# Another calendar for the sample group's attention inside a decoder-trunk kernel: where its cache loads, scores and values stand

## The chip, the cores and the metric

The kernel runs on the 8 cores of one Trainium2 chip, one program for all. Each core works on its own batch element of the prompt group (2048 tokens) and on 16 of the 128 sequences of the sample group (one token each). The metric is the device time in microseconds of the slowest core.

## What is computed

One layer of a hybrid decoder trunk; the lines that matter here are these:

```
x = x + cross_attn(rmsnorm(x, g_attn), mk, mv, w_q, w_o)
h = rmsnorm(x, g_ffn)
x = x + (jax.nn.silu(h @ w_gate) * (h @ w_up)) @ w_down

def cross_attn(h, k, v, w_q, w_o):            # 4 heads of 256, 256 memory tokens
    q = (h @ w_q).reshape(B, L, MEM_HEADS, MEM_HEAD_DIM)
    s = jnp.einsum('blhd,bmhd->bhlm', q, k).astype(jnp.float32) / math.sqrt(MEM_HEAD_DIM)
    p = jax.nn.softmax(s, axis=-1).astype(v.dtype)
    o = jnp.einsum('bhlm,bmhd->blhd', p, v).reshape(B, L, D_MODEL)
    return o @ w_o
```

Ahead of it a mixer (pooling and a convolution) is computed with its own projections. The prompt group shares one memory per core. Each of the 16 samples has a K cache and a V cache of its own (`ck`, `cv`), and every byte of them is used once.

## The kernel before

One hand-written program per engine: TensorE (PE), ScalarE (ACT), VectorE (DVE), GpSimd (POOL) and SyncE (SP). Every engine runs its own list in order and waits on semaphores. `S.up(name, key)` marks an event and `e.wait_ge(*S.at(name, key))` waits for it. So what sets the order of the work is the order in which each function writes it.

The prompt tokens are worked on in tiles 0 to 4 (264, 264, 512, 512 and 512 columns). Three stages matter here.

- **The score steps.** The prompt's cross attention goes in 16 units of 128 tokens, n = 0 to 15. Step n on PE is `scores(n)` (16 matmuls of 128x512), then for n = 6, 10 and 14 `values` of an earlier group (64 matmuls), then `turn(n - 2)` (8 transposes of the probabilities), then extras of single steps: `token_sums` (4 small sums, at 3, 6 and 8), the memory's value projection (n = 2), `fold_v` (32 matmuls, n = 4), and last one sample's scores. ACT does `exps(n)`, `squares` for coming norms and `turned(n - 2)`, which copies the transposed probabilities out. DVE does `maxima(n)` and `probabilities(n - 1)`. POOL sums the squares (`adds`, L1052) and issues loads.
- **The samples' part.** `load_kv(i)` on POOL (L1542) fetches sample i's K (i under 16) or sample i - 16's V into slot i % 3 of a ring of three 512 KB buffers. From the fourth load on it waits for `kv_used` of load i - 3, the event of the matmuls that read that slot last. `sample_scores(k)` on PE (L526, 8 matmuls of 16x256) and `sample_values(k)` (L545, 8 matmuls) each wait for their own load. All of them accumulate in PSUM bank 7, which the other work of this stretch skips. A softmax of the samples stands between scores and values.
- **The FFN.** The 22 column blocks of the FFN stand in four blocks of 6, 6, 5 and 5. In each, the tiles go 2, 3, 4, 1, 0, and `gate_up(bk, t, j)` (16 matmuls) is a step. Its weights come in 768 KB loads by `load_j(bk, j)` (L1547), also from POOL. At a tile's first step the `down` of the tile before follows (48 matmuls in the first block). In the first block, some steps end in sample values.

POOL's list for the score steps holds, in order: the first two K loads, and for each step n its `adds` and then `load_kv(n + 1)`. In step 3 it holds two FFN loads, a wait for the stores of the memory's V output (the SP queue's `v_out`, whose staging rows the ring's third slot overlies), `load_kv(2)` and a memset.

Of the kernel before, what the change touches and what calls it, by code (L numbers as in the profile page):

```python
# [138 lines left out]
GATES = [(0, 0), (0, 1), (1, 0), (1, 1), (0, 2), (1, 2), (0, 3), (1, 3)] + [(t, j) for t in (2, 3, 4) for j in range(4)]  # L139

WIN_AT = (0, 0, 1, 1)


def adder(key):
# [34 lines left out]
def build_program():  # L179
# [34 lines left out]
    with ExitStack() as es:  # L214
# [95 lines left out]
        def bank(i):  # L310
            return ps_t[:, i, :]
# [20 lines left out]
        def tensor_program(e, S):  # L332
# [185 lines left out]
            def sample_scores(k):  # L518
                if k == 0:
                    e.wait_ge(*S.at("qz"))  # L520
                    e.wait_ge(*S.at("bank7"))
                e.wait_ge(*S.at("kv%d" % (k % 3), k))
                kb = ring[:, k % 3, :].rearrange("p (f m) -> p f m", f=8)
                for dc in range(2):
                    for h in range(4):
                        i = e.matmul(out=bank(7)[32 * h:32 * h + 16, 0:256], lhsT=qz[:, 2 * h + dc, 16 * k:16 * k + 16],  # L526
                                     rhs=kb[:, 2 * h + dc, :], start=(k == 0 and dc == 0), stop=(k == NS - 1 and dc == 1),
                                     skip_group_check=True)
                i.then_inc(*S.up("kv_used", k))
# [8 lines left out]
            def sample_values(k):  # L538
                if k == 0:
                    e.wait_ge(*S.at("pz"))  # L540
                e.wait_ge(*S.at("kv%d" % ((NS + k) % 3), NS + k))
                vb = ring[:, (NS + k) % 3, :].rearrange("p (c n) -> p c n", c=2)
                for mc in range(2):
                    for h in range(4):
                        i = e.matmul(out=bank(7)[32 * h:32 * h + 16, 256:512], lhsT=pz[:, 2 * h + mc, 16 * k:16 * k + 16],  # L545
                                     rhs=vb[:, mc, h * 256:h * 256 + 256], start=(k == 0 and mc == 0),
                                     stop=(k == NS - 1 and mc == 1), skip_group_check=True)
                i.then_inc(*S.up("kv_used", NS + k))
# [80 lines left out]
            for n in range(NU):  # L629
                scores(n)  # L630
                if n == 0:
                    skip.append(7)
                    banks_of["before_samples"] = banks.freed_by[7]
                if n % 4 == 2 and n >= 6:
                    values((n - 6) // 4)
                if n >= 2:
                    turn(n - 2)
                if n == 3:
                    token_sums(1)
                if n == 6:  # L640
                    token_sums(2)
                if n == 8:
                    token_sums(3)
                if n == 2:
                    memory_rows(range(8), lambda k, j: w_v[:, k, j * 128:(j + 1) * 128], "v", "w_v")
                if n == 4:
                    fold_v()
                if n == 12:
                    norm_sum(("n3", 2))
                if n >= 2:  # L650
                    sample_scores(n - 2)
            sample_scores(14)
            sample_scores(15)
            turn(14)

# [26 lines left out]
            for bk, (j0, nj) in enumerate(BLOCKS):  # L682
                for t in FFN_TILES:
                    for j in range(nj):
                        gate_up(bk, t, j)
                        if bk == 0 and t == 2 and j == 0:
                            turn(15)
                        if bk == 0 and t == 2 and j == 2:
                            norm_sum(("n3", 3))
                        if bk == 0 and t == 2 and j == 1:  # L690
                            values(3)
                            sample_turn()
                        if bk == NBK - 1 and j == 0 and t in (4, 1, 0):
                            norm_sum(("n4", FFN_TILES[FFN_TILES.index(t) - 2]))
                        if j == 0 and pending:
                            down(*pending)
                        if bk == 0 and t == 3 and j == 1:
                            norm_sum(("n3", 4))
                        if bk == 0 and t == 4 and j == 0:
                            norm_sum(("n3", 1))  # L700
                        if bk == 0:
                            if t == 2 and j >= 3:
                                sample_values(j - 3)
                            if t == 3:
                                sample_values(3 + j)
                            if t == 4 and j < 4:
                                for k in range((9, 11, 13, 15)[j], (11, 13, 15, 16)[j]):
                                    sample_values(k)
                            if t == 4 and j == 4:
                                sample_o_turn()  # L710
                            if t == 4 and j == 5:
                                sample_out()
                                skip.clear()
                                banks.freed_by[7] = ("o_s",)
                            if t == 1 and j == 2:
                                norm_sum(("n3", 0))
                    pending = (bk, t, i_tile)
                    i_tile += 1
# [716 lines left out]
        def gpsimd_program(e, S):  # L1435
            def pooled(q, g):

                h0 = 16 if q == 0 else hcol(QT[q][0])
                w, src, x = POOL_W[g], pt[:, WIN_AT[g], :], a[:, g, :]
                if g == 0:  # L1440
# [161 lines left out]
            for i in range(2):  # L1602
                load_kv(i)
            for n in range(NU):
                if n < 3:
                    adds(("n2", 1), max(3 * n, 1), min(3 * n + 3, 8))
                if n == 3:
                    e.wait_ge(*S.at("v_ps", 7))
                    load_j(0, 0)
                    load_j(0, 1)  # L1610
                    for i in range(4):
                        e.wait_ge(*S.at("kv_store%d" % i, "v", 4 + i))
                    e.wait_ge(*S.at("VT", 7))
                    load_kv(2)
                    e.memset(pz, 0.0).then_inc(*S.up("pz0"))
                if n in (4, 5):
                    adds(("n2", 2), max(4 * n - 16, 1), 4 * n - 12)
                if n == 6:
                    adds(("n2", 3), 1, 8)
                if n == 10:  # L1620
                    adds(("n3", 2), 1, 8)
                if n >= 2:
                    load_kv(n + 1)
                if n == 15:
                    e.wait_ge(*S.at("s_ps", 15, 1))
                    load_j(0, 2)
                    load_j(0, 3)
            load_kv(17)
            load_kv(18)
            e.wait_ge(*S.at("av_ps", 3, 7))  # L1630
            load_j(0, 4)
            load_j(0, 5)
# [218 lines left out]
```

## Time and profile before

| | |
|---|---|
| median of 3 runs | 983.42 us (982.29 to 983.52) |
| the profiled execution, its own time | 985.22 us |
| its span, the slowest core (core 2) | 983.7 us |
| spans of all 8 cores | 967.7 to 983.7 us |
| PE busy on core 2 | 873.7 us (89%) |
| share of PE in the chain that ended last | 69% (DMA 8%, ACT 7%, DVE 7%, issue 5%, POOL 2%) |
| loads from POOL: samples' K, samples' V | 16 and 16, 512 KB each |
| their median time to landing | 6.7 and 6.4 us |

The span runs from the first to the last instruction of a core. The chain that ended last is followed back from the last instruction, at each step to what released it. An idle time of PE counts where PE is on that chain. A time in brackets with "<-" in a timeline is an engine's idle time ahead of the instruction, and what ended it.

### The profile page before, as it was taken

The numbers are of one execution on the slowest core, as the hardware profiler recorded it, in microseconds if no ns is written. First come the engines' busy times: TensorE is split into PE (matmuls) and PEld (weight loads), VectorE is DVE, ScalarE is ACT, GpSimd is POOL, SyncE is SP. The second block draws the span as 40 slices with busy tenths as digits, with TensorE's granted clock in tenths as the row PEclk, the third lists the DMA queues.
The fourth block names the chain that finished last, engine by engine and source line by source line (L and its number), as shares of the span: only waits on it lengthen the run. The fifth ranks groups of instructions, "written<-read, shape, count | busy, mean of one in ns | idle before, by whom it ended". The sixth has DMA issues, their size and how long they took to land.

```text
span 983.7 us, 15743 instructions; the slowest of 8 cores (967.7 to 983.7 us)
## 1 busy us (share of the span) xinstructions
PE 873.7 (89%) x5366; PEld 467.3 (48%) x5366; DVE 475.8 (48%) x882; ACT 353.7 (36%) x686; POOL 220.8 (22%) x258
## 2 busy tenths in 40 slices
PE   3767687799998799998989898999999999999984
PEld 2524335344555334444434357544485446744463
DVE  2456463815776564474546344233232334334755
ACT  2434565545645535545322222111111111113673
POOL 1060878462713234401100100100001000000240
PEclk9987889899999989999999999999999999999997
DMA  7991928056599733338626780530004400000223
GB/s 144 240 229 39 137 47 173 4 76 106 107 158 169 144 67 54 63 57 148 109 47 105 129 150 1 82 79 1 1 1 68 94 0 1 1 1 2 104 107 135
DMA packets 35613, 83.17 MB, mean 85 GB/s; under 512 B 3664, under 2 KB 20304, under 8 KB 34640
## 3 DMA queue, kind: packets, MB, share of 16 engines
q0 software_dynamic: 10368, 49.98, 29.6%
q1 hardware_dynamic: 25168, 32.20, 13.8%
q8 instruction: 45, 0.74, 0.3%
q14 instruction: 32, 0.26, 0.1%
HBM read 111.13 MB, written 12.12 MB: 125 GB/s over the span
## 4 chain that ended last, share of the span: by engine, by line
PE 69%; DMA 8%; ACT 7%; DVE 7%; issue 5%; POOL 2%; DVEq 0%; SPq 0%; ACTq 0%; POOLq 0%
PE ps L346 62%; DMA arena<-x 4%; PE ps L391 2%; DVE arena L1052 2%; POOL arena L1052 2%; DVE arena L1076 2%; DMA v_out<-arena 2%; PE ps L426 1%; DMA arena<-ck 1%; ACT arena L736 1%; PE ps L359 1%; ACT arena L859 1%; ACT L749 1%; DVE arena L1096 1%; DMA arena<-cv 1%
## 5 line engine op out<-in xcount | busy, mean ns | idle before, releaser
L346 PE MATMUL ps<-arena 128*128 128x512 bf16 (+3 forms) x4184 | 758.7, 342 | 35.3 <-DVE arena L1164 11.3
L346 PEld LDWEIGHTS ps<-arena 128*128 128x128 bf16 x4184 | 404.0, 100 | 380.4 <-issue 75.0
L1384 DVE TENSOR_TENSOR arena<-ps,arena 128x512 bf16<-128x512 f32 (+1 forms) x110 | 64.3, 587 | 214.6 <-PE ps L346 183.4
L990 ACT ACTIVATE arena<-ps 128x512 f32<-128x512 f32 (+1 forms) x110 | 56.0, 512 | 310.5 <-PE ps L346 310.0
L1219 DVE TENSOR_TENSOR arena<-arena,ps 128x512 f32<-128x512 f32 (+1 forms) x160 | 93.2, 584 | 65.1 <-PE ps L346 62.2
L736 ACT ACTIVATE arena<-arena 128x512 f32<-128x512 f32 (+2 forms) x152 | 80.6, 560 | 95.7 <-DVE arena L1052 47.0
L1052 DVE TENSOR_TENSOR arena<-arena 128x512 f32<-128x512 f32 (+1 forms) x87 | 60.4, 694 | 36.3 <-ACT arena L736 25.5
L1064 POOL TENSOR_TENSOR arena<-arena 128x512 f32<-128x512 f32 x16 | 20.3, 1309 | 188.0 <-ACT arena L752 188.0
L1547 POOL DMA_DIRECT2D arena<-w_ffn x22 | 11.7, 547 | 213.9 <-PE ps L346 205.2
L1052 POOL TENSOR_TENSOR arena<-arena 128x512 f32<-128x512 f32 (+1 forms) x35 | 42.1, 1204 | 75.1 <-ACT arena L736 61.8
L391 PE MATMUL ps<-arena 128*128 128x512 bf16 (+1 forms) x160 | 40.4, 389 | 17.7 <-DVE arena L1164 7.3
L1490 POOL TENSOR_TENSOR arena<-arena 128x526 f32<-128x526 f32 (+3 forms) x40 | 46.2, 1156 | 43.0 <-ACT arena L780 32.5
L1076 DVE SCALAR_TENSOR_TENSOR arena<-arena 128x512 bf16<-128x512 f32 (+2 forms) x64 | 44.5, 757 | 8.9 <-ACT arena L752 8.9
L859 ACT ACTIVATE arena<-ps,arena 128x256 bf16<-128x256 f32 x64 | 35.2, 560 | 30.1 <-DVE arena L1250 26.1
L1239 DVE TENSOR_REDUCE arena<-ps 128x2 f32<-128x512 f32 x32 | 21.7, 687 | 36.8 <-PE ps L346 36.7
L391 PEld LDWEIGHTS ps<-arena 128*128 128x128 bf16 x160 | 16.8, 107 | 38.8 <-issue 32.2
L1203 DVE TENSOR_TENSOR arena<-arena,ps 128x512 f32<-128x512 f32 (+1 forms) x40 | 22.0, 580 | 18.0 <-PE ps L346 17.7
L355 PE MATMUL ps<-arena 128*128 128x264 f32 x32 | 13.0, 549 | 19.0 <-ACT arena L736 18.9
L1212 DVE TENSOR_TENSOR arena<-arena,ps 128x512 f32<-128x512 f32 x32 | 21.5, 686 | 16.5 <-PE ps L346 16.4
L749 ACT ACT_TABLE_LOAD x11 | 14.1, 1283 | 40.4 <-PE ps L359 40.4
L426 PE MATMUL ps<-arena 128*32 128x512 bf16 x512 | 28.6, 379 | 0.0
L1449 POOL TENSOR_SCALAR arena<-arena 128x512 f32<-128x512 f32 (+1 forms) x16 | 25.1, 1571 | 2.7 <-POOL arena L1490 1.8
(129 smaller groups left out, 528.5 us busy)
## 6 DMA issues: line engine op xcount, KB each, us to landing
arena<-w_ffn POOLq DMA_DIRECT2D x22, 768.0 KB, 13.1
arena<-arena SPq DMA_DIRECT2D x32, 270.0 KB, 11.7
arena<-ck POOLq DMA_DIRECT2D x16, 512.0 KB, 6.7
arena<-cv POOLq DMA_DIRECT2D x16, 512.0 KB, 6.4
y<-arena SPq DMA_DIRECT2D x6, 1024.0 KB, 4.5
arena<-x SPq DMA_DIRECT2D x4, 1024.0 KB, 12.9
arena<-w_in POOLq DMA_DIRECT2D x6, 512.0 KB, 9.7
arena<-x SPq DMA_DIRECT2D x2, 1056.0 KB, 14.0
```

What stands on the lines that cost most here:

```text
L346: ins = e.matmul(out=out, lhsT=l, rhs=r, start=(i == 0), stop=(i == n - 1))
L391: i = e.matmul(out=bank(b)[:, 0:n], lhsT=w_in[:, 2 * j, k, :], rhs=rhs[k], start=(k == 0), stop=(k == 7))
L426: i = e.matmul(out=bank(b)[32 * h:32 * h + 32, :], lhsT=diag[:, 4 * c + h, k, :], rhs=R[:, c // 2, h, c % 2, 4 * k:4 * k + 512], start=(k ...
L736: e.activation(out=sq[:, k % 2, 0:n], in_=src[:, k, c0:c0 + n], func=AF.Square).then_inc(*S.up("sq", *key, k))
L859: e.activation(out=pr[p_slot(n)][:, h * 256:(h + 1) * 256], in_=bank(B_("ex", n, h // 2 * 2 + 1))[:, (h % 2) * 256:(h % 2) * 256 + 256], f ...
L990: e.activation(out=fsg[:, i_step % 2, 0:n], in_=bank(B_("silu", bk, t, j))[:, 0:n], func=AF.Silu).then_inc(*S.up("silu", bk, t, j))
L1052: e.tensor_tensor(out=t[:, 0:n], in0=sq[:, 0, 0:n] if k == 1 else t[:, 0:n], in1=sq[:, k % 2, 0:n], op=ALU.add).then_inc(*S.up(name, *key, k))
L1076: e.scalar_tensor_tensor(out=dst(k), in0=src[:, k, c0:c0 + n], scalar=col(gain + k), in1=acc[acc_of(key)][:, 0:n], op0=ALU.mult, op1=ALU.m ...
L1219: e.tensor_tensor(out=x, in0=x, in1=bank(B_("xf", bk, t, d))[:, 0:n], op=ALU.add).then_inc(*S.up("xf", bk, t, d))
L1384: e.tensor_tensor(out=inter[i_tile % 2][:, j, 0:n], in0=bank(B_("inter", bk, t, j))[:, 0:n], in1=fsg[:, i_step % 2, 0:n], op=ALU.mult).the ...
L1449: e.tensor_scalar(out=src[:, o:527], in0=src[:, o:527], scalar1=1.0 / w, scalar2=None, op0=ALU.mult).then_inc(*S.up("mean", q, g))
L1490: e.tensor_tensor(out=dst[:, lo:527], in0=src[:, lo:527], in1=src[:, lo - sh:527 - sh], op=ALU.add).then_inc(*(S.up("win", q, g) if last e ...
```

## The change

Two tables say after which step each sample's scores and values are computed, and POOL's loads follow the first of them. The scores begin in step 4 rather than 2, with the last one at the same place; five stand in steps 14 and 15 and behind them. The values begin one FFN step earlier, behind `gate_up(0, 2, 2)`, and end at the same place, in tile 4's fourth step. POOL issues `load_kv(k + 3)` at the head of the step after the one that has `sample_scores(k)`, ahead of that step's `adds`.

```diff
+SCORES_AT = [[], [], [], [], [0], [1], [], [2], [3, 4], [5], [6], [7], [8, 9], [10], [11, 12], [13, 14]]
+VALUES_AT = {(2, 2): [0], (2, 3): [1], (2, 4): [2], (2, 5): [3], (3, 0): [4], (3, 1): [5], (3, 2): [6], (3, 3): [7], (3, 4): [8],
+             (3, 5): [9], (4, 0): [10, 11], (4, 1): [12], (4, 2): [13, 14], (4, 3): [15]}
...
-                if n >= 2:
-                    sample_scores(n - 2)
-            sample_scores(14)
+                for k in SCORES_AT[n]:
+                    sample_scores(k)
             sample_scores(15)
...
                         if bk == 0:
-                            if t == 2 and j >= 3:
-                                sample_values(j - 3)
-                            if t == 3:
-                                sample_values(3 + j)
-                            if t == 4 and j < 4:
-                                for k in range((9, 11, 13, 15)[j], (11, 13, 15, 16)[j]):
-                                    sample_values(k)
+                            for k in VALUES_AT.get((t, j), []):
+                                sample_values(k)
...
             for n in range(NU):
+                for k in SCORES_AT[n - 1] if n else []:
+                    load_kv(k + 3)
...
-                if n >= 2:
-                    load_kv(n + 1)
...
-            load_kv(17)
-            load_kv(18)
+            for k in (16, 17, 18):
+                load_kv(k)
```

In the order below a row is one or more instructions of a line, with its output, its input and its shape. In the changed kernel all lines behind the tables stand 6 further down for PE (L346 is L352, L505 is L511, L526 is L532, L545 is L551).

PE in score steps 1 to 5, before: L505 are the transposes of `turn`, L378 is `token_sums`, the 64 matmuls of 128x256 are the memory's value projection, x32 is `fold_v`.

```order
L505 MATMUL ps<-arena 128x128 x8
L346 MATMUL ps<-arena 128x256 x64
L526 MATMUL ps<-arena 16x256 x8
L346 MATMUL ps<-arena 128x512 x16
L505 MATMUL ps<-arena 128x128 x8
L378 MATMUL ps<-arena 128x1 x4
L526 MATMUL ps<-arena 16x256 x8
L346 MATMUL ps<-arena 128x512 x16
L505 MATMUL ps<-arena 128x128 x8
L346 MATMUL ps<-arena 128x512 x32
L526 MATMUL ps<-arena 16x256 x8
L346 MATMUL ps<-arena 128x512 x16
```

And in the changed kernel:

```order
L511 MATMUL ps<-arena 128x128 x8
L352 MATMUL ps<-arena 128x256 x64
L352 MATMUL ps<-arena 128x512 x16
L511 MATMUL ps<-arena 128x128 x8
L384 MATMUL ps<-arena 128x1 x4
L352 MATMUL ps<-arena 128x512 x16
L511 MATMUL ps<-arena 128x128 x8
L352 MATMUL ps<-arena 128x512 x32
L532 MATMUL ps<-arena 16x256 x8
L352 MATMUL ps<-arena 128x512 x16
```

Behind `fold_v` PE had `sample_scores(2)`, which reads the load that follows the `v_out` stores; now it has `sample_scores(0)`, whose load was issued ahead of the score steps.

POOL over the whole of the score steps, from its first load of step 2 on, as a difference (L1547 are FFN weight loads, L1052 the adds):

```order
 L1052 TENSOR_TENSOR arena<-arena 128x512 [waits addg,sq] x6
-L1542 DMA arena<-ck 128x2048 [waits kv_used]
 L1547 DMA arena<-w_ffn 128x3072 [waits v_ps]
 L1547 DMA arena<-w_ffn 128x3072
 L1542 DMA arena<-ck 128x2048 [waits kv_store0,kv_store1,kv_store2,kv_store3,VT]
-L1615 MEMSET arena 128x2048
-L1542 DMA arena<-ck 128x2048 [waits kv_used]
+L1617 MEMSET arena 128x2048
```

One K load stood ahead of the two FFN loads and of the wait for the stores, and one behind the memset; both are gone from there. At the end of the same list:

```order
-L1542 DMA arena<-ck 128x2048 [waits kv_used] x5
-L1542 DMA arena<-cv 128x2048 [waits kv_used]
+L1542 DMA arena<-ck 128x2048 [waits kv_used] x7
 L1547 DMA arena<-w_ffn 128x3072 [waits s_ps]
 L1547 DMA arena<-w_ffn 128x3072
-L1542 DMA arena<-cv 128x2048 [waits kv_used] x2
+L1542 DMA arena<-cv 128x2048 [waits kv_used] x3
```

The last seven K loads now follow the last adds of the score steps, where five did, and the first V load stands behind the two FFN loads.

PE in steps 13 to 15 and behind them, before:

```order
L346 MATMUL ps<-arena 128x512 x80
L505 MATMUL ps<-arena 128x128 x8
L526 MATMUL ps<-arena 16x256 x8
L346 MATMUL ps<-arena 128x512 x16
L505 MATMUL ps<-arena 128x128 x8
L526 MATMUL ps<-arena 16x256 x24
```

And in the changed kernel:

```order
L352 MATMUL ps<-arena 128x512 x80
L511 MATMUL ps<-arena 128x128 x8
L532 MATMUL ps<-arena 16x256 x16
L352 MATMUL ps<-arena 128x512 x16
L511 MATMUL ps<-arena 128x128 x8
L532 MATMUL ps<-arena 16x256 x24
```

The first sample row is step 14 (one sample before, two now), the last holds samples 13, 14 and 15 in both.

## Rows read from the trace of the kernel before

**Rows 1.** The page: its first line.

```profile
span 983.7 us, 15743 instructions; the slowest of 8 cores (967.7 to 983.7 us)
```

**Rows 2.** PE's waits, 285 to 565 us: total us, times, longest.

```profile
PE ps L526 <- DMA arena<-ck: 8.9, 2, 5.7
...
PE ps L346 <- DVE arena L1384: 3.2, 1, 3.2
PE ps L545 <- DMA arena<-cv: 2.9, 1, 2.9
```

**Rows 3.** Timeline of PE, steps 4 to 6: start, duration, what, idle before.

```profile
333.77 6.16 PE L346 MATMUL ps<-arena 128*128 128x512 bf16 x20 [0.32 <-ACT arena L869]
345.59 0.61 PE L526 MATMUL ps<-arena 128*16 128x256 bf16 x8 [5.65 <-DMA arena<-ck]
346.13 6.14 PE L346 MATMUL ps<-arena 128*128 128x512 bf16 x16
...
352.97 3.63 PE L346 MATMUL ps<-arena 128*128 128x512 bf16 x16
357.08 13.97 PE L346 MATMUL ps<-arena 128*128 128x512 bf16 x64 [0.48 <-ACT arena L869]
```

**Rows 4.** Timeline of POOL, steps 3 and 4.

```profile
320.54 0.57 POOL L1542 DMA_DIRECT2D arena<-ck  x1
...
339.32 0.53 POOL L1542 DMA_DIRECT2D arena<-ck  x1 [17.07 <-DMA v_out<-arena]
```

**Rows 5.** Windows: us, busy by engine, granted TensorE clock (third from the right), DMA.

```profile
345.60:349.00 3.40, 3.40 (x15) 1.14 (x16) 0.00 (x0) 0.00 (x0) 1.78 (x2) 0.50 0.71 116
```

**Rows 6.** Timeline of ACT, steps 4 and 5: squares, then the exponentials of step 5.

```profile
343.50 1.15 ACT L736 ACTIVATE arena<-arena 128x512 f32<-128x512 f32 x2 [2.27 <-POOL arena L1052]
353.62 0.56 ACT L859 ACTIVATE arena<-ps,arena 128x256 bf16<-128x256 f32 x1 [8.97 <-DVE arena L1250]
```

**Rows 7.** Timeline of PE, steps 8 and 9.

```profile
382.25 0.61 PE L505 MATMUL ps<-arena 128*128 128x128 bf16 x8 [1.69 <-ACT arena L869]
383.45 1.02 PE L378 MATMUL ps<-arena 128*128 128x1 f32 x8 [0.59 <-POOL arena L1052]
384.40 0.40 PE L526 MATMUL ps<-arena 128*16 128x256 bf16 x8
384.73 5.31 PE L346 MATMUL ps<-arena 128*128 128x512 bf16 x16
```

**Rows 8.** Timeline of PE, steps 14 and 15 and the first FFN step.

```profile
442.05 0.40 PE L526 MATMUL ps<-arena 128*16 128x256 bf16 x8
...
446.38 0.61 PE L526 MATMUL ps<-arena 128*16 128x256 bf16 x16
450.29 0.60 PE L526 MATMUL ps<-arena 128*16 128x256 bf16 x8 [3.29 <-DMA arena<-ck]
...
451.65 4.61 PE L346 MATMUL ps<-arena 128*128 128x512 bf16 x16
```

**Rows 9.** Timeline of POOL, the last loads of the score steps.

```profile
443.00 0.53 POOL L1542 DMA_DIRECT2D arena<-ck  x1 [18.26 <-PE ps L526]
447.33 0.53 POOL L1542 DMA_DIRECT2D arena<-cv  x1 [3.80 <-PE ps L526]
447.85 1.07 POOL L1547 DMA_DIRECT2D arena<-w_ffn  x2
```

**Rows 10.** DMA issues, 442 to 444 us: count, KB each, us to landing.

```profile
arena<-ck POOLq DMA_DIRECT2D x1, 512.0 KB, 7.2
```

**Rows 11.** DMA issues in the window 447 to 447.5 us.

```profile
arena<-cv POOLq DMA_DIRECT2D x1, 512.0 KB, 6.6
```

**Rows 12.** DMA issues in the window 545.68 to 546 us.

```profile
arena<-cv POOLq DMA_DIRECT2D x1, 512.0 KB, 8.7
```

**Rows 13.** Timeline of PE, tile 4 of the FFN's first block.

```profile
544.19 0.61 PE L545 MATMUL ps<-arena 128*16 128x256 bf16 x16
544.74 3.63 PE L346 MATMUL ps<-arena 128*128 128x512 bf16 x16
...
551.58 0.40 PE L545 MATMUL ps<-arena 128*16 128x256 bf16 x8 [2.89 <-DMA arena<-cv]
551.91 5.31 PE L346 MATMUL ps<-arena 128*128 128x512 bf16 x16
...
561.26 0.40 PE L545 MATMUL ps<-arena 128*16 128x256 bf16 x8
```

**Rows 14.** Timeline of POOL, tile 4: a pair of V loads.

```profile
545.14 1.06 POOL L1542 DMA_DIRECT2D arena<-cv  x2 [14.16 <-PE ps L545]
```

## The prediction, made blind

> **What bounds the kernel now.** I read the page first, then PE's waits in the stretch that the change touches, then PE's timeline there, and at each wait on a cache load POOL's timeline and that load's time to landing. The span of the slowest core is 983.7 us [rows 1]; the profiled execution took 985.22 us, 1.5 more than its span and 1.8 above the median of 983.42, so a saving worked out on its span is taken off the median unchanged. In the list of waits the reader is to see that PE, which carries the chain, loses 8.9 us in two waits for K loads, 2.9 us in one for a V load and 3.2 us in one for DVE [rows 2]. The first three are the change's subject. I call them A, B and C.
>
> A: behind `fold_v`, PE waits 5.65 us for `load_kv(2)`, and the scores of step 5 behind it take 6.14 us, where the same 16 matmuls of step 6 take 3.63 [rows 3], because the granted clock in that stretch is 0.50, the 1.2 GHz level [rows 5]. That load is issued at 339.32, since POOL waited 17.07 us for the `v_out` stores [rows 4].
>
> B: at the end of the scores PE waits 3.29 us for `load_kv(15)` [rows 8]. It was issued at 443.00, after sample 12 in step 14 had freed its slot, and took 7.2 us [rows 9, 10].
>
> C: in tile 4, sample 12's values wait 2.89 us, and the next step takes 5.31 us [rows 13]. The load is the first of a pair issued at 545.14 [rows 14].
>
> **A goes.** Behind `fold_v` stands `sample_scores(0)`, landed long before; sample 2 moves to step 7, some 37 us after its load's issue. Removed: the wait of 5.65 us, the slow clock's share of step 5, 6.14 - 3.63 = 2.5, and 0.2 on the sample's own matmuls (0.61 against the 0.40 of an undisturbed one) [rows 3, 7]. Together 8.4 us.
>
> Is another engine next? ACT's squares in step 4 end at 343.50 + 1.15 = 344.65 [rows 6]. The scores of step 5 would end near 340.3 + 3.63 = 343.9, and ACT's exponentials began 1.35 us after that point (353.62 against 346.13 + 6.14 = 352.27), so they can begin at 345.3, after ACT is free. ACT would have to be 0.6 us later to bind. It should be earlier: POOL's adds, for which those squares wait, stand behind a wait for the stores, and one 512 KB load fewer is in flight beside the stores. A load in a queue takes about 3 us of it (below), so the stores should land that much sooner. If they do not, A still stands. From step 6 on, `values` (13.97 us of matmuls) gives the others room. POOL's `load_kv(3)` now stands ahead of the second half of step 5's adds and waits for sample 0 at the end of PE's step 4, which ends before ACT makes those squares. Price: nothing; POOL alone would be late, and PE behind `token_sums` in step 6, with 14 us of `values` between. The two waits in step 8 (1.69 and 0.59 us, [rows 7]) belong to a chain of POOL adds that starts at `token_sums(2)` and does not care what PE does meanwhile. In that chain's shadow stood samples 4 and 5, and now stands one; the one that moves out costs 0.3 us. A nets 8.1 us. Bounds: 5.6 if the clock were slow at step 5 all the same (`fold_v` itself ran 20 matmuls in 6.16 us, partly at the low level [rows 3]), 8.7 with nothing in the shadow.
>
> The Trainium skill, TensorE: Matmul & The Clock Gate, section HAM oscillation, says that a wait for a transfer that idles PE long enough drops the clock to half, so that the work behind it starts slow. Rows 3 and 5 agree. It speaks against the change at B, where the wait grows: by it, B costs clock beside the wait. The sum has that cost from rows.
>
> **B grows.** The ring has three slots. Samples 11 and 12 now both end step 14, so `load_kv(14)` and `load_kv(15)` both go out there, and samples 13, 14 and 15 want data within some 5 us. Before, one load was issued then, at 443.00; sample 12 had started at 442.05 [rows 8, 9]. Now sample 11 starts at that place, `load_kv(14)` takes load 15's place in time and lands at 443.0 + 7.2 = 450.2, when before PE resumed. `load_kv(15)` goes out 0.53 us later and lands behind it. How far, the pair at 545.14 shows: the first landed at 551.4 (the sample's start [rows 13] less the 0.1 us to react), the second, issued at 545.67, took 8.7 us [rows 12, 14] and landed at 554.4, 3.0 us later. From a queue in full swing, the V load issued at 447.33 took 6.6 us [rows 9, 11] and landed at 453.9, 3.7 us after load 15. I take 3.2. Sample 15 starts at 453.5, not 450.29: 3.2 us lost. The clock: after the wait of 3.29 us, the FFN's first step took 4.61, 1.0 above 3.63 [rows 8]; after 5.65 us, 2.5. Now 6.5 us of waiting lie around one sample's matmuls: 0.9 more than before. B costs 4.1 us; 2.0 if both loads take little (the first 5 us, the second 3 more), 6 at most (3.7, with 2.3 of clock).
>
> **C shrinks.** Sample 12's values follow `gate_up` (4, 1) alone; its load is issued when sample 9 is done, a whole tile boundary earlier (tile 3's last step, some 19 us before use). Samples 13 and 14 end the next step: from 544.74, 3.63 + 0.4 + 3.6 brings PE to 552.2, sample 13's load has landed at 551.4, sample 14's, the second of the pair, at 554.4. PE arrives there at 552.6 and waits 1.8. Then a step and sample 15: 554.4 + 0.4 + 3.6 = 558.4, where before it was at 561.26 [rows 13]. That is 2.9 if the clock holds and 1.2 if it falls as it did behind the two short waits of step 8 (1.69 and 0.59, then 5.31 us, [rows 7]). I take 2.0.
>
> **The values' start.** Sample 0 is one step earlier, behind `gate_up(0, 2, 2)`. What it needs of DVE hangs on `values(3)`, a whole step (3.6 us) ahead. It adds 0.3 us to the steps ahead of the wait for DVE (3.2 us, [rows 2]), which hides it; without that wait it would cost 0.3. V loads 0 to 2 are in flight behind FFN loads from about 447, 25 us and more before use. Nothing here.
>
> **Sum.** 8.1 - 4.1 + 2.0 = 6.0 us saved: span 977.7, profiled execution 979.2, median 977.4.
>
> **The rivals.**
> - **The last two loads come quickly** (B costs 2, and C's clock holds): 8.4 - 2.0 + 2.9 = 9.3 saved, 974.1 us. For it: a single load took 6.6 us even in a busy queue [rows 11]. Against it: load 15 took 7.2 in an idle one [rows 10].
> - **The gain at A is partly given back:** the clock stays low at step 5, and B costs its upper 6. Then 5.6 - 6 + 1.2 = 0.8 saved, 982.6 us, no change that can be told. For it, `fold_v`'s own slow stretch [rows 3]; against it, that stretch came well ahead of the wait and the low clock of step 5 followed 5.65 us of idling.
> - **Slower: the FFN loads hold up load 15.** The two `load_j` behind it wait only for the scores of step 15 and go out at about 446, ahead of the first V load and while loads 14 and 15 are in flight. If all four shared the engines evenly, 2.5 MB would move from 443 on; at 3.2 us for each 512 KB that is 16 us, and with the first load's further 4 us load 15 lands at 463, 9.5 later than in the sum. 983.4 - 6.0 + 9.5 = 986.9 us. It turns the result once load 15 lands 6 us later than 453.5. Against it: the V load at 447.33 took 6.6 us with the two FFN loads issued 0.5 us behind it [rows 9, 11].
> - **No change that matters:** the slowest core is held by something that the trace of core 2 does not show, and A moves into the chain of step 8. Against it: that chain starts on PE, behind A. About 983.
>
> The Trainium skill, DMA: Bandwidth & Descriptors, section Queues, rings and completion order, says that each DMA engine takes the descriptors of one ring in order and goes round between queues packet by packet. Both kinds of load come from POOL's queue, so by it the slower case would not happen; the V load's 6.6 us agrees. The stores on SP's queue share the engines with the loads by the same rule, and rows 4 agree.
>
> **How the numbers follow.** My sum's case 0.65 (its own range 974.5 to 980.5); quick loads 0.13; gain given back 0.09; no change by the last rival 0.06; FFN loads hold 0.05; other losses 0.02. 0.2%, about what a measurement of this kernel can tell, is 2.0 us. Faster: 0.65 + 0.13 and a third of the given-back case, 0.81 with rounding; same 0.12; slower 0.07. For 8 in 10 the range runs from 973.5, the quick loads, to 981.5, halfway to the given-back case.
>
> **What would show it.** A right: no wait on `ck` near 340, step 5's scores in 3.6 us, `values(0)` 8 us earlier. B right: two waits on `ck` behind step 15, some 3 us each, and the first FFN step at 5 us or more. C right: no wait at sample 12, one of 1 to 2.5 us at sample 14. The prediction fails if a wait on ACT or POOL in steps 5 to 8 takes A's place, or if load 15 takes over 12 us.

## The result and the profile after

The changed kernel takes 977.61 us in the median of 20 runs, the one before 983.47 in as many. The ratio is 0.9942 with a 95% interval of 0.9927 to 0.9957, which is 5.7 us less (4.2 to 7.2). The forecast was 977.4. Each median counts all 20 executions; five of either kernel ran in a slower state of the chip, and the ratio, like the comparisons of core spans further down, is over the other 15, whose medians are 983.1 and 976.5. The sum came out, but two of its terms did not, and their errors nearly cancel; the stretches below show it.

The slowest core is now core 7; before it was core 2. The first line and the chain's shares from the new page:

```profile
span 978.4 us, 15743 instructions; the slowest of 8 cores (962.2 to 978.4 us)
...
PE 70%; DVE 8%; DMA 7%; ACT 7%; issue 5%; POOL 2%; DVEq 0%; ACTq 0%; POOLq 0%; SPq 0%
```

Two lines of the view of all cores of the same run:

```profile
core 2: 966.6 us, clock 0.958
core 7: 978.4 us, clock 0.953
```

The span fell by 5.3 us, but core 2 alone fell by 17. The eight cores run the same program, and which of them meets slow transfers differs from profile to profile. So I compare stretches averaged over all eight cores. A stretch runs from one landmark on PE's timeline to another: turn n is the group of 8 transposes that `turn(n)` writes, the first of them turn 0. The FFN stretch runs from the samples' transposes behind `values(3)` to those behind the last sample's values in tile 4.

| mean of 8 cores, us | turn 1 to 3 (A) | turn 6 to 7 (step 8) | turn 13 to 15 (B) | FFN stretch (C) |
|---|---|---|---|---|
| before | 27.5 | 7.1 | 8.1 | 91.5 |
| changed | 18.7 | 8.6 | 12.5 | 87.5 |
| difference | -8.9 | +1.5 | +4.4 | -4.0 |

The two stretches between with one more sample each (turn 8 to 11, turn 12 to 13) add 0.2 apiece, so that the sum is -6.6. The start of turn 0, ahead of everything that was changed, came 2.0 us later in the mean in this execution, and what follows the FFN stretch took the same 418.2 us (418.3 before).

**A.** PE on core 7, the timeline that answers to [rows 3] (start, duration, what, idle before):

```profile
335.97 4.53 PE L352 MATMUL ps<-arena 128*128 128x512 bf16 x20 [0.32 <-ACT arena L869]
340.43 0.40 PE L532 MATMUL ps<-arena 128*16 128x256 bf16 x8
340.76 3.63 PE L352 MATMUL ps<-arena 128*128 128x512 bf16 x16
...
345.09 3.63 PE L352 MATMUL ps<-arena 128*128 128x512 bf16 x16
349.20 13.97 PE L352 MATMUL ps<-arena 128*128 128x512 bf16 x64 [0.48 <-ACT arena L869]
```

The sample's matmuls follow `fold_v` with no wait. The scores of steps 5 and 6 both take 3.63 us, and the wait ahead of `values(0)` is the old 0.48: on this core ACT did not become the limit. On cores 0 and 1 that wait is 0.65 and 0.88, so there ACT binds by 0.2 and 0.4 us; in the mean the stretch from turn 3 to turn 6 is unchanged (30.2 us).

**Step 8.** The timeline that answers to [rows 7], and the window behind it (the granted clock is the third number from the right):

```profile
374.37 0.61 PE L511 MATMUL ps<-arena 128*128 128x128 bf16 x8 [2.10 <-ACT arena L869]
375.56 1.27 PE L384 MATMUL ps<-arena 128*128 128x1 f32 x8 [0.59 <-POOL arena L1052]
376.76 1.03 PE L532 MATMUL ps<-arena 128*16 128x256 bf16 x16
377.72 4.54 PE L352 MATMUL ps<-arena 128*128 128x512 bf16 x16
```

```profile
377.00:380.00 3.00, 3.00 (x23) 1.12 (x16) 1.00 (x5) 3.00 (x10) 1.05 (x2) 0.57 0.75 113
```

The wait for POOL's chain is 0.4 us longer, since less work stands in its shadow (POOL's adds release ACT's squares, and behind these stands the copy that PE waits for). Behind it the two samples take 1.03 us, where two at the full clock take 0.61, and the scores of step 9 4.54 instead of 3.63.

**B.** The timelines of PE and POOL on core 7 that answer to [rows 8, 9]:

```profile
434.33 0.61 PE L532 MATMUL ps<-arena 128*16 128x256 bf16 x16
...
438.88 0.40 PE L532 MATMUL ps<-arena 128*16 128x256 bf16 x8
442.17 0.40 PE L532 MATMUL ps<-arena 128*16 128x256 bf16 x8 [2.89 <-DMA arena<-ck]
446.51 0.60 PE L532 MATMUL ps<-arena 128*16 128x256 bf16 x8 [3.95 <-DMA arena<-ck]
...
447.87 5.31 PE L352 MATMUL ps<-arena 128*128 128x512 bf16 x16
```

```profile
435.29 1.06 POOL L1542 DMA_DIRECT2D arena<-ck  x2 [18.26 <-PE ps L532]
439.05 1.05 POOL L1547 DMA_DIRECT2D arena<-w_ffn  x2 [2.71 <-PE ps L352]
```

The second K load's issue (count, KB, us to landing), which is the price that the sum turned on:

```profile
arena<-ck POOLq DMA_DIRECT2D x1, 512.0 KB, 10.6
```

The pair goes out at 435.29, the second load at 435.82, and that one lands at 446.4, when sample 15 starts. On core 1 the same two waits are short:

```profile
431.37 0.40 PE L532 MATMUL ps<-arena 128*16 128x256 bf16 x8 [1.32 <-DMA arena<-ck]
433.84 0.61 PE L532 MATMUL ps<-arena 128*16 128x256 bf16 x8 [2.07 <-DMA arena<-ck]
...
435.20 5.57 PE L352 MATMUL ps<-arena 128*128 128x512 bf16 x16
```

There the two samples start 2.5 us apart; on core 7, 4.3, and over the eight cores between 2.5 and 4.8. Behind the two waits on core 7 the granted clock is 0.50, the 1.2 GHz level:

```profile
447.00:450.00 3.00, 3.00 (x17) 1.59 (x14) 1.03 (x4) 1.48 (x3) 0.53 (x1) 0.50 1.00 150
```

The Trainium skill, TensorE: Matmul & The Clock Gate, section HAM oscillation, says that PE starts slow behind a long enough wait for a transfer. This window agrees.

**C.** Tile 4 on core 7, which answers to [rows 13]:

```profile
543.53 0.40 PE L551 MATMUL ps<-arena 128*16 128x256 bf16 x8
543.86 3.63 PE L352 MATMUL ps<-arena 128*128 128x512 bf16 x16
547.80 0.40 PE L551 MATMUL ps<-arena 128*16 128x256 bf16 x8 [0.31 <-DMA arena<-cv]
551.07 0.61 PE L551 MATMUL ps<-arena 128*16 128x256 bf16 x8 [2.87 <-DMA arena<-cv]
551.60 6.32 PE L352 MATMUL ps<-arena 128*128 128x512 bf16 x16
```

Sample 12 does not wait, sample 14 does, as forecast. The pair's second load is waited for 2.5 to 2.9 us on cores 0, 3 and 7; no wait for a V load is above 0.5 on the others. A second part of C stands ahead of tile 4, at the head of tile 3, where PE waits for DVE and then does 48 `down` matmuls. On core 2 before, and on core 7 after:

```profile
497.08 12.21 PE L346 MATMUL ps<-arena 128*128 128x512 bf16 x48 [3.24 <-DVE arena L1384]
...
494.00 10.52 PE L352 MATMUL ps<-arena 128*128 128x512 bf16 x48 [1.46 <-DVE arena L1384]
```

At the full clock they take 10.52 us. They took 11.9 us or more on seven of the eight cores before and on three after.

### The profile page after: what moved, and what is told of

It is laid out like the page before. It is cut to its first block, busy times and chain, and to the rows that moved or that the text cites. A ratio compares the mean times of both kernels' runs of the same rounds, so it can differ in the third digit from the quotient of the medians.

```text
span 978.4 us, 15743 instructions; the slowest of 8 cores (962.2 to 978.4 us)
## 1 busy us (share of the span) xinstructions
PE 871.1 (89%) x5366; PEld 467.6 (48%) x5366; DVE 474.6 (49%) x882; ACT 353.9 (36%) x686; POOL 223.5 (23%) x258
## 4 chain that ended last, share of the span: by engine, by line
PE 70%; DVE 8%; DMA 7%; ACT 7%; issue 5%; POOL 2%; DVEq 0%; ACTq 0%; POOLq 0%; SPq 0%
PE ps L352 63%; DMA arena<-x 3%; PE ps L397 2%; DVE arena L1052 2%; DMA arena<-ck 2%; POOL arena L1052 2%; DVE arena L1076 2%; DMA arena<-w_in 1%; PE ps L432 1%; ACT arena L736 1%; PE ps L365 1%; ACT arena L859 1%; DMA arena<-cv 1%; DVE arena L1066 1%; ACT L749 1%
## 5 line engine op out<-in xcount | busy, mean ns | idle before, releaser
L352 PE MATMUL ps<-arena 128*128 128x512 bf16 (+3 forms) x4184 | 757.5, 342 | 31.5 <-DVE arena L1164 12.6
L352 PEld LDWEIGHTS ps<-arena 128*128 128x128 bf16 x4184 | 405.2, 100 | 374.1 <-issue 66.4
L1052 DVE TENSOR_TENSOR arena<-arena 128x512 f32<-128x512 f32 (+1 forms) x87 | 60.6, 696 | 33.3 <-ACT arena L736 23.0
L1547 POOL DMA_DIRECT2D arena<-w_ffn x22 | 11.7, 546 | 222.8 <-PE ps L352 209.5
L1052 POOL TENSOR_TENSOR arena<-arena 128x512 f32<-128x512 f32 (+1 forms) x35 | 42.9, 1226 | 55.5 <-ACT arena L736 43.0
L859 ACT ACTIVATE arena<-ps,arena 128x256 bf16<-128x256 f32 x64 | 35.2, 560 | 22.7 <-DVE arena L1250 18.4
L361 PE MATMUL ps<-arena 128*128 128x264 f32 x32 | 12.5, 539 | 16.6 <-ACT arena L736 16.5
## 6 DMA issues: line engine op xcount, KB each, us to landing
arena<-w_ffn POOLq DMA_DIRECT2D x22, 768.0 KB, 12.8
arena<-arena SPq DMA_DIRECT2D x32, 270.0 KB, 12.2
arena<-w_in POOLq DMA_DIRECT2D x6, 512.0 KB, 12.6
arena<-x SPq DMA_DIRECT2D x2, 1056.0 KB, 15.3
```

What stands on the lines that cost most here:

```text
L352: ins = e.matmul(out=out, lhsT=l, rhs=r, start=(i == 0), stop=(i == n - 1))
L859: e.activation(out=pr[p_slot(n)][:, h * 256:(h + 1) * 256], in_=bank(B_("ex", n, h // 2 * 2 + 1))[:, (h % 2) * 256:(h % 2) * 256 + 256], f ...
L1052: e.tensor_tensor(out=t[:, 0:n], in0=sq[:, 0, 0:n] if k == 1 else t[:, 0:n], in1=sq[:, k % 2, 0:n], op=ALU.add).then_inc(*S.up(name, *key, k))
```

## The experiments

Ten kernels were timed against the one before, in five rounds each. The stretches are the mean of the eight cores in one profile, as above. The last column is taken from all the executions that the ratio counts: by how much the mean of the eight cores' spans is below that of the kernel before.

| kernel | median us | ratio to before (95%) | A | step 8 | B | C | mean span less, us |
|---|---|---|---|---|---|---|---|
| scores only | 978.97 | 0.9949 (0.9929 to 0.9970) | 18.2 | 8.8 | 12.4 | 91.5 | 3.4 |
| values only | 978.92 | 0.9973 (0.9950 to 0.9995) | 26.8 | 7.4 | 8.2 | 87.2 | 4.0 |
| one sample ahead | 970.55 | 0.9877 (0.9852 to 0.9902) | 18.4 | 8.4 | 7.7 | 88.0 | 12.2 |
| two samples ahead | 970.65 | 0.9860 (0.9831 to 0.9888) | 18.2 | 8.5 | 6.8 | 88.0 | 12.5 |
| shadow | 974.32 | 0.9905 (0.9877 to 0.9933) | 18.4 | 6.7 | 12.3 | 87.2 | 8.8 |
| ahead of down | 971.40 | 0.9884 (0.9866 to 0.9902) | 18.7 | 9.1 | 12.8 | 84.8 | 9.2 |
| FFN loads behind | 974.24 | 0.9925 (0.9899 to 0.9951) | 18.2 | 8.9 | 12.0 | 86.9 | 7.0 |
| all, faulty | 970.98 | 0.9886 (0.9867 to 0.9906) | 18.2 | 13.0 | 8.5 | 84.6 | 8.9 |
| all, spread | 964.58 | 0.9817 (0.9797 to 0.9838) | 18.2 | 6.9 | 6.8 | 85.4 | 16.3 |
| the changed one again | 977.98 | 0.9946 (0.9928 to 0.9965) | 18.2 | 8.8 | 13.2 | 87.2 | 7.8 |

From turn 0 to the end of the FFN stretch the profiles are, in this order, 3.2, 4.2, 11.5, 11.8, 8.9, 8.1, 8.0, 10.0, 17.0 and 6.5 us shorter than the one before, within 1.3 us of that column each. So what the stretches of single profiles say holds for the other executions too. The metric is another matter: it is the latest core, and how far that one stands behind the mean differs between kernels (4.1 to 8.9 us).

My theory going in: A, B, C and step 8 are four separate terms, each set by where a sample stands against its load. The rivals were that they hang together (what is gained at one is only time shifted), and that the traffic costs and not its place.

**Each table alone.** The scores' calendar with the old values, and the other way round:

```diff
-VALUES_AT = {(2, 2): [0], (2, 3): [1], (2, 4): [2], (2, 5): [3], (3, 0): [4], ..., (4, 1): [12], (4, 2): [13, 14], (4, 3): [15]}
+VALUES_AT = {(2, 3): [0], (2, 4): [1], (2, 5): [2], (3, 0): [3], ..., (4, 0): [9, 10], (4, 1): [11, 12], (4, 2): [13, 14], (4, 3): [15]}
```

> The scores' new calendar with the values' old one. By the traces, averaged over the eight cores, the changed kernel saves 8.9 us between the second and fourth turn (place A), gives back 1.5 at step 8 and 0.4 around it, loses 4.4 at the end of the scores (B) and saves 4.0 in the FFN's first block (C). If C's saving belongs to the values' table, this kernel is 8.9 - 1.5 - 0.4 - 4.4 = 2.6 us faster than before, about 980.9 us, with waits for V loads in tile 4 as before (3.6 us a core). Rival: the values' table does nothing and C follows the scores' shift in time alone; then this kernel takes 977.6 us like the changed one.

> The values' new calendar with the scores' old one. If C belongs to the values' table: waits for ck as before (5.7 and some 2 us a core), the ones for cv in tile 4 down from 3.6 to 1.3 us a core, and 2 to 4 us saved, 979.4 to 981.4 us. The prediction's sum gave it 2.0 (981.4). Rival, the values' table does nothing: 983.4 us.

The stretches fall apart cleanly. With scores only, A and B are as in the changed kernel and C as before (91.5); with values only, A and B are as before (26.8 and 8.2) and C is 87.2. So C belongs to the values' table. The ratios give 5.0 us (2.9 to 7.0) and 2.6 us (0.5 to 4.9); their sum agrees with the 5.7 of the whole only within those intervals, and the first is nearer the rival's 977.6 than my 980.9. They are ratios of the latest core. The mean spans, which no single core sets, fell by 3.4 and 4.0 us: together 7.4, beside the 7.8 of the changed kernel run again. With the stretches, this decides for the theory.

**B: one or two samples ahead of the long matmuls.**

```diff
-SCORES_AT = [..., [10], [11, 12], [13, 14]]
+SCORES_AT = [..., [10], [12], [13, 14]]
+EARLY = {14: [11]}
...
+                for k in EARLY.get(n, []):
+                    sample_scores(k)
                 if n % 4 == 2 and n >= 6:
                     values((n - 6) // 4)
```

> The changed kernel, with sample 11's scores moved ahead of the 64 matmuls of step 14 instead of behind them, so that one K load and not two is still to be fetched when step 14 ends. If B's growth is the second late load (landing about 3 us behind the first, with the clock that it costs), the two waits at the end of the scores become one of 1.2 to 3.3 us as before the change, and this kernel is 4.4 us faster than the changed one, about 973.2 us. Rival: the loads issued by then compete with the two FFN loads issued at step 15's scores, which stay where they are; then the last K load still lands late and less than 2 us come back (975.6 or more).

> As the kernel before in this list, with samples 11 and 12 both ahead of the 64 matmuls of step 14. No K load is late at the end then: no wait for ck behind step 15. The price is that sample 12 is wanted some 8 us after its load's issue, the second of a pair that takes 8.7 to 10.3 us: a wait of 1 to 2 us ahead of the 64 matmuls. Against the changed kernel 4.4 + 2.0 (B as it was) + 1 (clock) - 1.5 = 5.9 us faster, about 971.7 us. Rival: the time moves on to a wait for V loads or DVE in the FFN's first tile, since the V loads go out in the same order behind the FFN loads; then no faster than with one sample ahead, 973.2.

POOL's list changes with it: the load that sample 11 makes room for, `load_kv(14)`, goes out at the head of step 14 and no longer behind it. With one sample ahead, one wait is left. PE of core 0 there:

```profile
435.71 0.61 PE L533 MATMUL ps<-arena 128*16 128x256 bf16 x16
438.89 0.46 PE L533 MATMUL ps<-arena 128*16 128x256 bf16 x8 [2.57 <-DMA arena<-ck]
```

B is 7.7, 4.8 us less than in the changed kernel and below the old 8.1, and the ratio is 6.4 us better (0.9877 against 0.9942). Theory held, and its rival did not: the FFN loads stood where they were. With both ahead no K load is late at the end, yet B falls only from 7.7 to 6.8: behind the samples the turn now waits 1.5 us for DVE's probabilities, which the wait for the load had covered. And the stretch from turn 11 to 12 grows by 1.1 us, since sample 12's load is young. No difference between two ahead and one can be told: the medians are 970.65 and 970.55, the mean spans 12.5 and 12.2 us less. I had expected 971.7 for two and 973.2 for one.

**Step 8.**

```diff
-SCORES_AT = [[], [], [], [], [0], [1], [], [2], [3, 4], [5], ...]
+SCORES_AT = [[], [], [], [], [0], [1], [2], [3], [4], [5], ...]
```

> The changed kernel with samples 2, 3 and 4 in steps 6, 7 and 8 instead of 7, 8 and 8. Two samples' scores stand again between the second and the third token sum, in the shadow of POOL's chain of adds, and one rather than two ahead of step 9. If the 1.5 us by which the stretch from turn 6 to turn 7 grew (7.1 to 8.6 us in the mean of the cores) come from the emptied shadow (0.4 us more waiting at turn 6, one sample more behind it, and the clock that follows the longer wait), the stretch goes back to about 7.2 us and the kernel is 1.5 us faster than the changed one, about 976 us. Rival: the growth is where the clock's low stretch happens to fall in this execution; then the stretch stays at 8 to 9 us less the 0.3 of the sample.

The stretch fell to 6.7, and the kernel by 3.6 us in the ratio (0.9905; the interval reaches down to 0.9 us against the changed kernel's 0.9942, whose own interval is left out of this). That 6.7 is below the old 7.1 is scatter: the waits are the same, and what differs is on how many cores the clock fell. PE of core 1:

```profile
361.57 0.61 PE L511 MATMUL ps<-arena 128*128 128x128 bf16 x8 [1.69 <-ACT arena L869]
362.76 1.02 PE L384 MATMUL ps<-arena 128*128 128x1 f32 x8 [0.59 <-POOL arena L1052]
363.72 0.40 PE L532 MATMUL ps<-arena 128*16 128x256 bf16 x8
364.04 3.63 PE L352 MATMUL ps<-arena 128*128 128x512 bf16 x16
```

The wait is back at 1.69, and the scores run at full speed. Five of the eight cores show a stretch of 5.9, where two did before the change and none in the changed kernel (7.7 to 9.4). The sample and the wait make 0.7 of the difference, so the clock makes the rest, about 1.2. The next stretch gives 0.3 back (19.1 us instead of 18.8), as two cores wait 1.7 us for a K load there. The changed kernel run again had 8.8, and the five other profiles with its waits at step 8 had 8.4 to 9.1, so it was not one execution's luck.

**C.**

```diff
+AHEAD_OF_DOWN = {(3, 0): [4], (4, 0): [11]}
...
+                        for k in AHEAD_OF_DOWN.get((t, j), []) if bk == 0 else []:
+                            sample_values(k)
                         if j == 0 and pending:
                             down(*pending)
```

> The changed kernel with one value sample ahead of the down matmuls at the head of tile 3 and one at the head of tile 4, so that no step but these has two samples. If the waits for cv left in tile 4 (0.4 us on the cores with quick loads, 2.5 to 3.2 on those with slow ones) come from two loads issued as a pair there, they go, and 1.3 us in the mean and up to 3 to 4 with the clock on a slow core come back: about 975 us. Rival: the sample ahead of the down matmuls of tile 3 waits for its own load, and tile 4's waits move there, no gain.

The samples behind the steps, 5 to 10 and 12 to 15, then stand one to a step. No core waits for a V load any more, and the FFN stretch is 84.6 us on seven of eight cores; the mean is 2.7 less than in the changed kernel. Tile 4 on core 0:

```profile
536.70 0.40 PE L552 MATMUL ps<-arena 128*16 128x256 bf16 x8
...
540.59 0.40 PE L552 MATMUL ps<-arena 128*16 128x256 bf16 x8
...
544.47 0.39 PE L552 MATMUL ps<-arena 128*16 128x256 bf16 x8
...
548.36 0.40 PE L552 MATMUL ps<-arena 128*16 128x256 bf16 x8
```

The kernel is 5.7 us faster than the changed one by the ratio, more than the 2.7 of the stretch's mean. The spans say where part of the rest is: the latest core stands 5.4 us behind the mean of the eight here, and 7.0 and 8.9 in the changed kernel's two sets of executions. The waits removed stood mostly on the cores that were late, and the latest core is the metric. The rival, a wait at tile 3, did not show.

**Do the FFN loads hold up load 15?**

```diff
                     e.wait_ge(*S.at("s_ps", 15, 1))
-                    load_j(0, 2)
-                    load_j(0, 3)
             for k in (16, 17, 18):
                 load_kv(k)
+            load_j(0, 2)
+            load_j(0, 3)
```

> The changed kernel with the two FFN loads that stood ahead of the first V load moved behind the third V load, so that they are issued after sample 15's scores. Theory: loads of one queue are served in order, so the FFN loads took nothing from K loads 14 and 15; the two waits at the end of the scores stay (turn 13 to turn 15 in 12.5 us in the mean) and the time stays at 977.6. Rival, the prediction's slower case in a weak form: the FFN loads share the DMA engines with load 15; then its landing comes up to 3 us earlier and the kernel is 1 to 3 us faster.

In the mean B is 12.0, and by that the theory looks right. Core by core it is less clear. In the changed kernel's two profiles, B is 11.3 to 11.7 us (once 8.9) on four cores and 12.8 to 15.8 on the other four. With the FFN loads behind, it is 11.5 on four and 12.4 to 12.6 on the other four. Three more kernels have the same end of the scores with the FFN loads ahead (scores only, shadow, ahead of down). Over all five profiles the slower four have means of 13.2 to 14.8 us, and none of these twenty cores is below 12.7. So the FFN loads seem to cost the slow cores 0.7 to 2.3 us, and they cost the quick ones nothing that shows. That is from one profile with the loads behind, and it is not the bare cost of a load in flight: in their place the first V load goes out while load 15 is still on its way. The Trainium skill, DMA: Bandwidth & Descriptors, section Queues, rings and completion order, has it that each DMA engine takes one ring's descriptors in order; the four quick cores agree with that. What the other four lose to was not tried; the section on the hardware says what it may be. The ratio, 0.9925 against 0.9942, can't tell 1.7 us.

**All of it.** The first attempt put samples 3 and 4 together into step 6:

```diff
+SCORES_AT = [[], [], [], [], [0], [1], [3, 4], [5], [6], [7], [9, 10], [11], [12], [13], [15], []]
+EARLY = {6: [2], 10: [8], 14: [14]}
```

> All of it together: scores in steps 4 to 14, with samples 2, 8 and 14 ahead of the 64 matmuls of steps 6, 10 and 14, no more than two behind any step, two or three in POOL's shadow of steps 6 to 8, and the values as in the kernel with samples ahead of the down matmuls. By the stretches of the traces against the changed kernel: 4.4 + 3.7 us at the end of the scores (turn 13 to 15 down to 4.4 us, the 8.1 of before less its own wait and clock), 1.5 at step 8, 1.3 to 3 in tile 4: 10 to 12 us, 966 to 968 us. Rival: with the V loads still issued behind the FFN loads, a wait for an FFN load or for DVE in tile 2's steps takes up 2 to 4 us of it, 969 to 971 us.

It missed. The wait came back at step 8, for sample 6; PE and POOL of core 4:

```profile
378.90 0.60 PE L534 MATMUL ps<-arena 128*16 128x256 bf16 x8 [5.39 <-DMA arena<-ck]
```

```profile
371.07 1.26 POOL L1057 TENSOR_TENSOR arena<-arena 128x512 f32<-128x512 f32 x1 [0.49 <-POOL arena L1057]
372.28 1.64 POOL L1547 DMA_DIRECT2D arena<-ck  x3
```

The slots of samples 3 and 4 were free some 10 us before, but POOL issues the three loads only behind its chain of adds. Neither my number nor my rival had looked at POOL's own list; that 970.98 us lies in the rival's range, by another cause, is luck. The end of the scores missed too, 8.5 us for the 4.4 expected: on every core PE waits 2.3 us there for DVE's probabilities. With the samples spread to suit it:

```diff
+SCORES_AT = [[], [], [], [], [0], [1], [3], [4], [5], [6], [8, 9], [10], [], [11], [13], [14]]
+EARLY = {6: [2], 10: [7], 14: [12]}
```

> The last kernel's idea with its fault mended: there samples 3 and 4 stood together in step 6, and samples 6, 7 and 8 wanted loads that POOL could issue only after its chain of adds of step 6, which took 5.4 us of PE at step 8. Now samples 3 and 4 stand in steps 6 and 7 (both in the shadow of that chain), 5 in 8, 6 in 9, 7 ahead of step 10's long matmuls, 8 and 9 behind them, 10 in 11, 11 in 13, 12 ahead of step 14's long matmuls, 13, 14 and 15 behind steps 14 and 15. The values as in the kernel with samples ahead of the down matmuls. If no load is late anywhere, the stretch from turn 6 to 7 takes 6 to 7.5 us (12.95 in the faulty one, 8.6 in the changed one), from turn 13 to 15 about 6.5 to 7 us (12.5 in the changed one), and the FFN's first block stays at its 84.6 (87.5): 1.9 + 5.8 + 2.9 = 10.6 us faster than the changed kernel, 967 us. Rival: what the cache loads cost is their traffic and not their place, so that another wait takes up most of it; then 970 us, as the three partly mended kernels.

> The changed kernel itself, unaltered, on the same chip as the spread one, for a direct comparison: 977.6 us (between 976 and 979), and the stretches as in its first profile in the mean of the cores: turn 6 to 7 in 8.6 us, turn 13 to 15 in 12.5, the FFN's first block in 87.5. If the stretch at step 8 is a matter of where the clock's low stretch falls in one execution, it comes out different here by a microsecond or more.

The spread kernel takes 964.58 us, 18 us less than before (0.9817), and 13 less than the changed kernel on the same chip; 967 was expected. The mean span is 8.4 us below that of the changed kernel; the rest of the 13 is the latest core, which stands 4.1 us behind the mean here and 8.9 there. Step 8 and B came as expected (6.9 and 6.8). C is 85.4 for 84.6: on four cores the `down` matmuls behind the wait for DVE at tile 3 take 12.1 us or so instead of 10.5, and no V load is waited for. What is left at B is DVE; PE of core 1:

```profile
434.35 0.61 PE L534 MATMUL ps<-arena 128*16 128x256 bf16 x16
436.70 0.61 PE L513 MATMUL ps<-arena 128*128 128x128 bf16 x8 [1.74 <-DVE arena L1260]
437.19 3.61 PE L354 MATMUL ps<-arena 128*128 128x512 bf16 x16
```

A K load is waited for on two cores only, 1.4 and 1.7 us. So it is mostly the place of the loads that costs and not their traffic, since all kernels move the same bytes.

## Why the prediction was right, and where not

- **A's wait and clock: right.** 8.4 were forecast, and with the matmuls of the one sample that left the stretch (0.3) that makes 8.7 for the way from turn 1 to turn 3; 8.9 came in the mean of the cores. Part of that is something else: `fold_v`, which the sum left as slow as it was (6.16 us), ran slow on five cores before and on two after, 0.6 us in the mean, so that 8.0 remain for the 8.4. Over all profiles it ran slow on 8 of 16 cores with the old scores' calendar and on 6 of 80 with the new ones; why is open. That ACT is not next held on six of the eight cores. The stores did come sooner: in the mean `load_kv(2)` goes out 13.4 us behind turn 1, where it had been 16.1.
- **A's netting: the step that failed, by size.** I wrote that the one sample leaving the shadow of POOL's chain "costs 0.3 us". The stretch grew by 1.5. The sample's 0.3 was right and so was the 0.4 of waiting it implies, but a longer wait also brings the lower clock, and I priced that at B and C and not here, though the row with 5.31 us for step 9's scores [rows 7] was on my list. The shadow kernel gives it back. (The first rival's sum leaves the same 0.3 out, with 8.4 for 8.1.)
- **B: right in kind, small by a little.** Two waits on K loads, load 15 as the second of a pair: 4.1 forecast, 4.4 measured, 5.1 in the second profile. The one-sample-ahead kernel shows that the pair is the cause. The spacing of the two landings, 3.2 in the sum, was 2.5 us on the quick cores and up to 4.8 on their neighbours, so 3.2 is near the mean of two kinds and not what one core does.
- **C: right in kind, half the size.** 2.0 forecast, 4.0 measured, 4.2 by values only. I read the pair's landing on one core, which happened to be a slow one, and applied a wait of 1.8 us. On five cores it was at most 0.5. In the mean the waits for V loads fell from 3.6 to 1.3 us; the rest of the 4.0 is 0.4 of waits for DVE and FFN loads and 1.4 of clock. About half of that clock stands behind the wait for DVE at tile 3, where the sum had no term; there the number of slow cores scatters (seven before, three after, none when the changed kernel was run again).
- **The rivals.** The slower one, FFN loads behind load 15, exists at most in a weak form, 0.7 to 2.3 us on half of the cores instead of 9.5. That the stores and the loads share the engines is not what [rows 4] show: they show POOL's wait for the stores and nothing of what the stores waited for. The values' earlier start cost nothing, as said: the wait for DVE at the head of tile 3 took it up (3.4 us in the mean before, 2.5 after, with 0.5 of it moved to waits for FFN loads).
- The sum was 6.0; the stretches give 6.6 and the runs 5.7. The agreement with the median is in part luck: C's error covers that of step 8.

## What the runs showed of the hardware

**One core of each neighbouring pair has the slow loads.** In nine profiled executions PE waits for a K load at the end of the scores; they have 36 pairs of neighbouring cores (0 and 1, 2 and 3, and so on). In 35 of them the core that reaches turn 13 later by its own clock has the longer stretch B. With other pairings (0 with 2, 0 with 3, or 0 with 4, and so on) it is 28, 26 and 24 of 36, so the neighbour matters. In the changed kernel's second profile the later four take 15.3, 14.7, 14.2 and 14.9 us, their neighbours 11.6, 11.5, 11.5 and 11.6. The Trainium skill, HBM Reference, section Specifications (TRN2), says that the two cores of a domain share its bandwidth. This would fit: the later core's last K loads would meet the earlier core's FFN and V loads. But it wasn't tested. Each core's time is counted from its own first instruction, so that it is not known which of two neighbours is later in fact, and a core that is served worse than its neighbour in the whole execution would also be both late and slow. Which of the two it is stays open.

**Two short waits in a row brought the lower clock, and not always.** At step 8 PE waits for ACT and, after one turn, for POOL. Before the change (1.69 and 0.59 us) two of eight cores went through at full clock, in values only, with the same waits, two, in the shadow kernel five. Where the first wait is 2.1 us, in seven profiles, none of 56 cores did. Between the changed kernel and the shadow kernel the clock makes 1.2 us in the mean of the cores, more than the 0.4 by which the waits differ.

## What to carry to other kernels

A load's cost is set by when its slot becomes free and by what stands ahead of its issue in the issuing engine's list. So put the consumer that frees a slot ahead of a long block of other work, and never let two of the last loads become ready to issue at once. Where the issuing engine also computes, look at what its list holds between the slot's release and the load. Price a wait together with the clock behind it every time it grows, also the ones that look like a shadow. And take a transfer's time from several cores: from one core's rows I took 3.2 us between two landings, while the eight cores had from 2.5 to 4.8.
